# Softmax attention: one value product of 256 columns for both query tiles of a head pair, and another order on the tensor engine

### What is the reference?

```python
# layer 0, latents: 16 heads, 256 local + 256 context keys
s = jnp.concatenate([s_loc + bias, s_ctx], axis=-1)
p = jax.nn.softmax(s, axis=-1)
y = einsum(p_loc, v_win) + einsum(p_ctx, vc)
# layer 0, context: 16 heads, 256 keys
s = jnp.einsum('bqkgd,bskd->bkgqs', q, k) * (dh ** -0.5)
o = jnp.einsum('bkgqs,bskd->bqkgd', jax.nn.softmax(s, axis=-1), v)
# layer 1, latents: window of 128 to each side, 256 context keys and a sink
s = jnp.concatenate([s_loc, s_ctx, s_sink], axis=-1)
p = jax.nn.softmax(s, axis=-1)
y = einsum(p[..., :3 * T], v_blk) + einsum(p[..., 3 * T:3 * T + C], vc)
```

### What was edited?

The value products of an odd turn now cover the even group n-3 and the odd group n-2 together: each product has both query tiles as its 256 moving columns, from the two slots of `prob_t` that belong to one head. They wait for the copies of both groups, and they stand before the transposes of that turn; in an even turn there are no value products. `att_o` rises by two at once, and ScalarE's copy waits for the whole pair before. The functions of ScalarE and VectorE keep their order.

```diff
--- before.py
+++ after.py
@@ -1001,23 +1001,23 @@
                     mm.then_inc(att_t, 1)
 
             def att_values(groups, m, base):
-                heads, keys, _, _, _, qt = groups[m]
+                heads, keys = groups[m][:2]
                 g = m + base
                 pr = g // 2
-                if g % 2 == 0 and pr >= 2:
+                if pr >= 2:
 
                     pe.wait_ge(att_l, pr - 1)
                 if g == 0:
                     pe.wait_ge(S["ada_read"], ST["wo0"].base["ada_read"])
                 if base and m == 0:
                     stage_end(pe, ST["v1"], ("a1",))
-                pe.wait_ge(att_e, 2 * g + 2)
+                pe.wait_ge(att_e, 2 * g + 4)
                 for t in range(keys // P):
                     for a in range(2):
-                        mm = pe.matmul(out_bank(g)[a * HD:(a + 1) * HD, qt * P:(qt + 1) * P], heads[a][2][t],
-                                       prob_t[:, 2 * (g % 2) + a, t * P:(t + 1) * P], start=(t == 0), stop=(t == keys // P - 1),
+                        mm = pe.matmul(out_bank(g)[a * HD:(a + 1) * HD, 0:SEQ], heads[a][2][t],
+                                       prob_t[:, a:4:2, t * P:(t + 1) * P], start=(t == 0), stop=(t == keys // P - 1),
                                        skip_group_check=True)
-                mm.then_inc(att_o, 1)
+                mm.then_inc(att_o, 2)
 
             def attention(groups, base):
 
@@ -1027,10 +1027,10 @@
                 for n in range(1 if base else 0, n_g + 2):
                     if n + 1 < n_g:
                         att_scores(groups, n + 1, base)
+                    if n % 2 and n >= 3:
+                        att_values(groups, n - 3, base)
                     if 0 <= n - 1 < n_g:
                         att_transpose(groups, n - 1, base)
-                    if 0 <= n - 2 < n_g:
-                        att_values(groups, n - 2, base)
 
             gemm("qk0")
             gemm("v0")
@@ -1525,7 +1525,7 @@
                 act.wait_ge(att_t, 2 * g + 2)
                 if g >= 2:
 
-                    act.wait_ge(att_o, g - 1)
+                    act.wait_ge(att_o, g - g % 2)
                 gs = slice(2 * (g % 2), 2 * (g % 2) + 2)
                 A(prob_t[:, gs, 0:keys], bank_pair[2][:, :, 0:keys], ACT.Copy).then_inc(att_e, 2)
```

### What does the profiler show before the change?

How to read it: one execution, slowest core, us unless ns; L and a number is a source line. 1 busy time by engine, 2 the same in 40 slices (tenths; PEclk the granted TensorE clock), 3 DMA queues, 4 the chain that set the end, 5 groups by cost and what they waited for, 6 DMA issues and landing times.

```text
span 1692.9 us, 32530 instructions
## 1 busy us (share of the span) xinstructions
PE 1603.6 (95%) x11874; PEld 1420.5 (84%) x11874; DVE 1293.5 (76%) x2221; ACT 861.1 (51%) x1484; POOL 114.0 (7%) x194
## 2 busy tenths in 40 slices
PE   6999899899999999799899999789999999899999
PEld 4778666688888888685799999689999998699999
DVE  5899897788767877679677776777887686578874
ACT  4664386343223333357565554355555585556552
POOL 0001030000000014140001212000000000000000
PEclk9999999999999999899999999999999999999999
DMA  9246651335556765350356668635555544055554
GB/s 367 93 134 230 221 153 39 136 119 188 202 190 227 266 202 150 119 166 16 110 173 212 213 208 301 241 122 172 178 186 189 185 163 149 13 174 184 176 197 138
DMA packets 81596, 292.22 MB, mean 173 GB/s; under 512 B 10816, under 2 KB 12864, under 8 KB 79568
## 3 DMA queue, kind: packets, MB, share of 16 engines
q1 hardware_dynamic: 69680, 249.09, 42.8%
q0 software_dynamic: 11808, 41.68, 7.5%
HBM read 270.74 MB, written 18.68 MB: 171 GB/s over the span
## 4 chain that ended last, share of the span: by engine, by line
PE 74%; DVE 17%; issue 4%; ACT 3%; DMA 2%; ACTq 0%; DVEq 0%; SPq 0%; POOLq 0%
PE bank L772 22%; PE bank L774 22%; PE bank L773 22%; DVE w_lo L1679 2%; DVE prob L2284 1%; DVE bank L1691 1%; DVE bank L2266 1%; PE bank L987 1%; DVE ada_raw L1692 1%; PE bank L1000 1%; DVE stat L2272 1%; PE bank L1017 1%; DMA ada_raw<-ada_w 1%; DVE qk L1915 1%; DMA raw<-weights 1%
## 5 line engine op out<-in xcount | busy, mean ns | idle before, releaser
L772 PE MATMUL bank<-u_hi,w_hi 128*128 128x256 f32 (+1 forms) x1936 | 614.6, 317 | 32.7 <-DVE u_lo L2097 18.8
L773 PE MATMUL bank<-u_lo,w_hi 128*128 128x256 f32 (+1 forms) x1936 | 602.0, 311 | 0.0
L774 PE MATMUL bank<-u_hi,w_lo 128*128 128x256 f32 (+1 forms) x1936 | 601.8, 311 | 0.0
L1679 DVE TENSOR_TENSOR w_lo<-raw,w_hi 128x1024 fp32r<-128x1024 f32 x372 | 452.1, 1222 | 150.7 <-ACT w_hi L1221 138.6
L1221 ACT ACTIVATE w_hi<-raw 128x1024 fp32r<-128x1024 f32 x360 | 376.0, 1051 | 175.3 <-PE bank L774 145.6
L772 PEld LDWEIGHTS bank<-u_hi,w_hi 128*128 128x128 f32 x1936 | 373.7, 193 | 60.7 <-issue 37.5
L773 PEld LDWEIGHTS bank<-u_lo,w_hi 128*128 128x128 f32 x1936 | 374.0, 193 | 22.2 <-issue 3.8
L774 PEld LDWEIGHTS bank<-u_hi,w_lo 128*128 128x128 f32 x1936 | 373.7, 193 | 18.6
L772 PE MATMUL bank<-hid_hi,w_hi 128*128 128x512 f32 (+1 forms) x512 | 174.1, 340 | 0.0
L774 PE MATMUL bank<-hid_hi,w_lo 128*128 128x512 f32 (+1 forms) x512 | 172.1, 336 | 0.0
L773 PE MATMUL bank<-hid_lo,w_hi 128*128 128x512 f32 (+1 forms) x512 | 172.1, 336 | 0.0
(11 more groups left out here) (330 smaller groups left out, 2243.9 us busy)
## 6 DMA issues: line engine op xcount, KB each, us to landing
raw<-weights SPq DMA_DIRECT2D x372, 512.0 KB, 3.3
ada_raw<-ada_w SPq DMA_DIRECT2D x80, 512.0 KB, 4.1
ada_first<-ada_w SPq DMA_DIRECT2D x16, 512.0 KB, 13.8
bias_sb<-bias_na POOLq DMA_DIRECT2D x16, 256.0 KB, 3.2
toep_dram<-zeros POOLq DMA_DIRECT2D x8, 512.0 KB, 9.0
bat_dram<-bat POOLq DMA_DIRECT2D x16, 256.0 KB, 4.4
ca_dram<-ca POOLq DMA_DIRECT2D x16, 256.0 KB, 3.9
s_bat<-bat_dram POOLq DMA_DIRECT2D x4, 1024.0 KB, 8.0
```

Of the source, the lines that this page charges most:

```text
L772: pe.matmul(dst, wh, hi[:, kt, xs], start=first, stop=False)
L773: pe.matmul(dst, wh, lo[:, kt, xs], start=False, stop=False)
L774: return pe.matmul(dst, wl, hi[:, kt, xs], start=False, stop=final)
L1679: TT(w_lo[:, slot, :], raw[:, slot, :], w_hi[:, slot, :].bitcast(F32), ALU.subtract).then_inc(S["lo"], 1)
```

### How long did it take before?

| | before |
|---|---|
| median of three runs | 1693.41 us |
| the profiled execution, its own time | 1694.75 us |
| its span | 1692.9 us |
| granted clock of PE over the span | 0.982 |
| 205 to 249 us (latents): PE, VectorE, ScalarE busy | 43.49, 41.17, 35.89 us of 44 |
| 249 to 281 us (context): the same | 31.52, 25.36, 28.43 us of 32 |
| 772 to 818 us (sliding window): the same | 43.04, 40.18, 36.56 us of 46 |
| 512 keys: span of a group's scores, transposes, values on PE | 1.13, 1.09, 1.09 us |
| 256 keys: the same | 0.70, 0.66, 0.66 us |
| 256 keys: copy at 258.15 us, the next copy at 259.96 us | 0.60 us each |

### What was predicted before the run?

A loop through ScalarE, newly holding a pair's values, was taken to set the attentions' pace. Extra 4.6, 3.9 and 5.8 us for the stages and about 1 at the tails, less slack, made 14 us: 1707 us, range 1696 to 1713.

### What happened to the run time?

The edit cost 1.1% of the run time.

The change made the kernel slower: 1708.65 us median of four runs (1707.31 to 1713.07) against 1691.96 us before (1689.6 to 1693.47); the ratio is 1.0109, with a 95% interval of 1.0094 to 1.0125. The profiled execution after took 1709.62 us with a span of 1707.8 us; PE's granted clock is 0.980, against 0.982 before.

What follows compares the result with a forecast made beforehand.

Steps and rivals of the forecast that it cites:

- the direction: Whole kernel: slower than before by more than 0.2%, chance 0.84.
- the mechanism: Both attentions: a pair's values newly stand between odd copy and next even transposes, in a loop through ScalarE; 6.9 us against VectorE's 6.21.
- PE saves little: Value products on PE: doubling columns removes only the fixed cost; a pair 1.9 us (2.04 before) or 0.95 us (1.18).
- The sum: Both attentions: loop links added to a time per pair, then extra time over about seven pairs per stage; 14 us in all.
- The loop's length: Time for a pair: 6.9 us with latents, 4.15 with context, 7.0 with sliding window; before 6.21, 3.60 and 6.17.
- The terms: Extra time over about seven pairs each: latents 4.6 us, context 3.9, sliding window 5.8, plus about 1 at the tails.
- the two tails: Ends of the two attentions: the last values are a whole pair's, about 1 us more together.
- some slack: At the starts: an unitemised deduction from the added terms, leaving 14 us.
- The other side: Attention loop: copies start earlier, VectorE keeps pace with 512 keys, PE saves 0.2 us per context pair; 1691 us, not slower.

### Why was the prediction right?

It said 1707 us, and 1708.65 us were measured; the direction and the mechanism held. The difference was forecast as 14 us, on top of the 1693.41 us then known for the kernel before; measured are 16.7 us between the medians. That the absolute time was met within 2 us is partly luck: with a fourth run the median of before fell to 1691.96 us.

The main cause of the outcome is that the values of a pair stand in one block of 1.88 us (1.01 us with the context) between a copy and the next transposes on PE, inside a loop through ScalarE's exponentials. That loop takes 6.81 us for a pair with the latents, 4.22 us with the context and 6.99 us with the sliding window, where 6.21, 3.60 and 6.17 us were taken before. With the new order alone and the old products the kernel had the same loop and took 1701.70 us, against 1689.40 us of before on the same chip (ratio 1.0077). With the new product spread over two turns, 1.01 us in each as before the change, it had the old pace and took 1692.97 us against 1690.95 us (ratio 1.0010). In the new order the product of 256 columns adds a part of its own: 5.9 of the 16.8 us that the two attentions lose in the traces, 4.6 of them at their ends.

Point by point:

- That PE saves little was right, and it saves less than was said. The sum took 1.9 us in place of 2.04 us for a pair's values as the gain of the wide product. Measured is 1.88 us for sixteen records of 256 columns in one block, but also 1.90 us for thirty-two of 128 columns in one block, and 1.01 us for eight of 256 where sixteen of 128 took 1.02 us. With 256 keys 0.95 us were estimated for a pair and 1.01 us measured, and 1.02 us with the narrow products in one block. So what little is saved comes from having one block in place of two, not from wider products. The Trainium skill, "Perfetto Trace Analysis", Optimizing Tensor Performance, says that "Larger matmuls are more efficient than smaller matmuls, when possible"; at 128 against 256 columns on half the array's columns no run here shows a gain, and the measurement decides. The Trainium skill, "TensorEngine Tiling (Array Packing)", Key Properties, says that a change of the tiling mode drains the engine; that fits the 0.14 us between two blocks and one (2.04 against 1.90 us), though no run here separates the drain from other costs at a block's edge.
- The loop's length: 6.9, 4.15 and 7.0 us were forecast for latents, context and sliding window, 6.81, 4.22 and 6.99 us measured. One link of it was named wrongly. The prediction put the odd group's copy behind the exponentials; the copy is there, but the scores that reuse the exponentials' bank run beside it and end later (1.13 against 1.04 us with the latents). The two are so near each other that the sum hardly felt it.
- The terms: 4.6, 3.9 and 5.8 us were forecast for seven pairs in each stage and 1 us for the two tails, less some slack, which brought 15.3 to 14 us. Measured from even copy to even copy are 3.8 us for seven steps with the latents, 6.3 us for seven with the sliding window, and 5.3 us for the context, which has eight steps and not seven; the first of them, at the passage from the latents, alone costs 1.2 us. Behind the last even copy of each attention it is 0.46 and 0.94 us, 1.4 us together, near the 1 us forecast. With the latents the loss is smaller than seven times 0.60 us because the kernel before took 6.27 us for a pair on average and not 6.21 us. So errors of either sign partly cancelled.
- The sum has no term for what happened in the last pair but one of the second attention. The step from its even copy to the next took 8.48 us, against the 6.99 us of the loop and 6.03 us before. With no scores left to do, PE was idle for 1.55 us until both copies were there, and its granted clock then fell: the values took 3.34 us against 1.88 us, at a mean granted clock of 0.56, between the levels of 1.2 and 2.4 GHz. The idle time by itself did not make the step longer than the loop, since the values started 3.79 us after the even copy, against 4.01 us in the loop; the lower clock did, by 1.46 of the 1.49 us. With two narrow products in the same order the first one ran before the second copy, PE idled 0.43 us, the clock stayed at 1.00 and the step took 5.90 us.
- The other side, that the loop would have slack and VectorE keep its pace, did not come about in any of the three stages; ScalarE's copies waited 37.9 us for transposes, against 4.4 us before.

My own first account of the fix was incomplete as well. With the undivided block behind the transposes and room for four groups of turned probabilities I expected 1691 us and got 1702.97 us: out of ScalarE's loop, the block falls into one through the scores and VectorE, of 6.78 us. Neither of the two places tried for the undivided block keeps the old pace.

What stays open: the size of the wide product's own part. It is 5.9 us by the traces; by the times it is 8.0 us between the order alone (1701.70 us) and the changed kernel with a second buffer (1709.74 us), which had the changed kernel's pace. Why the clock fell at that place is open too. And the run that restored the pace differs from the one with the undivided block behind the transposes in two things, the halves and the output one turn later; no run has the later output alone. In the 6.78 us loop of the undivided block the output is not a link, so that the halves did it is argued from the rows.

### What carries over to other kernels?

Where engines in order hand work around in a ring, a step costs what it adds to the longest loop, not what it adds to its engine: before merging two short blocks of work into one long one, follow the chain through every engine's order once around and put the merged block into it. Two blocks of 1.02 us that fit in the slack of two turns can be free, and one block of 1.88 us in one turn cost 0.6 to 0.8 us for every pair. A product that needs two inputs also starts only with the later one, which shows at the end of a stage, where there is nothing else to do.

### What did the runs show of the hardware?

For these products, with a float32 operand and 64 of the array's columns in each of two heads' products side by side, the time of a block goes with the number of columns streamed: sixteen records of 128 columns and eight of 256 both take about 1.02 us. In one block of two groups they come to 1.88 us with 256 columns and 1.90 us with 128.

An idle time of PE of 1.55 us near the end of the second attention was followed by a mean granted clock of 0.56 in the changed kernel and 0.54 with the second buffer added, and one of 2.08 us with the values behind the transposes by 0.50. But with the values behind the transposes and room for four groups an idle time of 1.71 us was not followed by a fall (1.00), and neither was one of 0.43 us with the order alone. So the length of the idle time alone does not decide it, and these runs do not show what does.
